# First modulation weights loaded in pairs of column blocks, first two products ordered by the pairs

### What is the reference?

```python
c_act = jax.nn.silu(c)
mod = (c_act @ w_ada[l] + b_ada[l])[:, None, :]          # (1024) @ (1024 x 6144)
sh1, sc1, g1, sh2, sc2, g2 = jnp.split(mod, N_MOD, axis=-1)
h = rmsnorm(x, norm1_g[l]) * (1 + sc1) + sh1
y, ... = mixer(h, ...)                                   # begins with z = h @ w_in
x = x + g1 * y
h = rmsnorm(x, norm2_g[l]) * (1 + sc2) + sh2
x = x + g2 * (jnp.square(jax.nn.relu(h @ w_ff1[l])) @ w_ff2[l])
```

### What was edited?

The first 8 column blocks are loaded in 4 pairs: each of a pair's two transfers brings 256 columns (runs of 1 KB in memory) where it brought 128 (runs of 512 B), and a pair fills two neighbouring slots, so it can be loaded only when both are free. `modulate_cols` reads its half of the pair by a stride. The order of the issues follows. TensorE takes the steps of the two first products from two tables (`WITH_COLS`, `AFTER_COLS`) instead of a fixed distance behind the columns; in a step the product of the low weight half with `hhi` stands as it did, between the other two. ScalarE and VectorE take their steps in an order that makes the low half of a row next to its high half; GpSimd makes the low weights of the second unit after one row of samples instead of two.

```diff
@@ -106,13 +106,11 @@
 ADA = MROUNDS * KD
 ADA_AFTER = {1: 4, 2: 4, 3: 3, 4: 3, 5: 2}
-COLS_AHEAD = 3
+WITH_COLS = {2: [(0, 0)], 3: [(0, 1)], 4: [(0, 3)], 5: [(1, 1)], 6: [(0, 4)], 7: [(0, 5)]}
+AFTER_COLS = {3: [(0, 2), (1, 0)], 5: [(1, 2), (1, 3)], 7: [(1, 4), (1, 5), (0, 6), (0, 7), (1, 6), (1, 7)]}
 TAPS = {"ga": (19, 18, 9), "u": (4, 4), "v": (7, 7, 2), "gc": (5, 5, 2), "gb": (5, 5, CK + 1)}
-LAG = 2
 HT = 262
@@ -349,6 +347,10 @@
             slot = q % ADA_SLOTS
             return span((YAB_AT, FFW_AT)[slot // 2] + slot % 2 * 2048, 2048)
+        def ada_pair(k):
+            return span((YAB_AT, FFW_AT)[k // 2 % 2], 4096).rearrange("p (k m n) -> p k m n", k=KD, m=2)
         def piece(i, h, p):
@@ -621,17 +623,18 @@
             def load_ada(q):
-                if q >= ADA_SLOTS:
-                    sp.wait_ge(ada_used, q - ADA_SLOTS + 1)
-                dst = ada(q)
                 if q < KD:
+                    if q >= ADA_SLOTS:
+                        sp.wait_ge(ada_used, q - ADA_SLOTS + 2)
                     for m in range(2):
-                        sp.dma_start(dst.rearrange("p (k m n) -> p k m n", k=KD, m=2)[:, :, m, :],
-                                     w_ada[0, :, m * D + q * P:m * D + (q + 1) * P].rearrange("(k p) n -> p k n", p=P)
+                        sp.dma_start(ada_pair(q)[:, :, m, :],
+                                     w_ada[0, :, m * D + q * P:m * D + (q + 2) * P].rearrange("(k p) n -> p k n", p=P)
                                      ).then_inc(ada_loaded[q % ADA_SLOTS], 16)
                 else:
                     b, k = q // KD, q % KD
-                    sp.dma_start(dst, w_ada[0, k * P:(k + 1) * P, b * 2048:(b + 1) * 2048]
+                    free = q - ADA_SLOTS
+                    sp.wait_ge(ada_used, free + 1 if free >= KD else free // 2 * 2 + 2)
+                    sp.dma_start(ada(q), w_ada[0, k * P:(k + 1) * P, b * 2048:(b + 1) * 2048]
                                  ).then_inc(ada_loaded[q % ADA_SLOTS], 16)
             for i in range(KD):
@@ -647,12 +650,12 @@
             sp.dma_start(taprow[:], conf_w.rearrange("l a n -> (l a n)").rearrange("(c p) -> c p", p=P)
                           ).then_inc(vec_loaded, 16)
             load_ada(0)
-            load_ada(1)
             load_w(0)
             load_ada(2)
-            load_ada(3)
             load_w(1)
-            for q in range(4, KD + ADA_SLOTS):
+            load_ada(4)
+            load_ada(6)
+            for q in range(KD, KD + ADA_SLOTS):
                 load_ada(q)
             q = KD + ADA_SLOTS
             for u in range(2, U_FF):
@@ -880,7 +883,7 @@
             link(nc.gpsimd.tensor_tensor(hs[:], xT[:, :, T:N], wk[0][:, T:N].unsqueeze(1).broadcast_to([P, KD, S]),
                                          ALU.mult))
             for k in range(KD):
-                if k == LAG:
+                if k == 1:
                     low(1, 1, 8)
                 pool.wait_ge(gains_ready, k + 1)
                 sample_h(A1, 0, k, k + 1)
@@ -1072,14 +1075,23 @@
             spread_copy(1, CHUNK_AT["norm1"], 1)
             spread_copy(1, CHUNK_AT["norm1"], 2)
             cols_to_rows(1)
-            for k in range(KD):
-                if k + 1 < KD:
-                    cols_bias(k + 1)
-                h_high(k)
-                if k + 2 < KD:
-                    cols_to_rows(k + 2)
-                if k == 1:
-                    high_of(1)
+            cols_bias(1)
+            h_high(0)
+            cols_to_rows(2)
+            h_high(1)
+            cols_bias(2)
+            cols_to_rows(3)
+            high_of(1)
+            h_high(2)
+            cols_bias(3)
+            h_high(3)
+            for k in range(4, KD):
+                cols_to_rows(k)
+                if k % 2:
+                    h_high(k - 1)
+                cols_bias(k)
+                if k % 2:
+                    h_high(k)
             def ya_high(c):
                 n = CHUNK_AT[("ya", c)]
@@ -1561,9 +1573,10 @@
                 if k == 0:
                     dve.wait_ge(rstd_ready, NT)
                 h_pre(k)
+                if k == 1:
+                    h_low(0)
                 if k:
-                    h_low(k - 1)
-            h_low(KD - 1)
+                    h_low(k)
@@ -2251,27 +2264,21 @@
                                                     stop=(i == len(blocks) - 1 and w is wlo))
                 return last
-            def products_of_two(u0, outs, ahead, before):
-                for step in range(KD + LAG + ahead):
-                    before(step)
-                    for j in range(2):
-                        k = step - ahead - LAG * j
-                        if not 0 <= k < KD:
-                            continue
-                        if k == 0:
-                            low_made(pe, u0 + j)
-                        for w, x in ((whi, hhi), (wlo, hhi), (whi, hlo)):
-                            if j == 0 and w is whi:
-                                pe.wait_ge(hhi_ready if x is hhi else hlo_ready, k + 1)
-                            for t in range(NT):
-                                last = nc.tensor.matmul(outs[j][:, t, 0:TW], w[:, (u0 + j) % 2, k, :],
-                                                        x[:, k, t * TW:(t + 1) * TW],
-                                                        start=(k == 0 and w is whi and x is hhi),
-                                                        stop=(k == KD - 1 and x is hlo))
-                        if k == KD - 1:
-                            last.then_inc(psum_full, 1)
+            def cols_step(j, k, out):
+                if k == 0:
+                    low_made(pe, j)
+                if j == 0:
+                    pe.wait_ge(h_sample_ready, k + 1)
+                for w, x in ((whi, hhi), (wlo, hhi), (whi, hlo)):
+                    if j == 0 and w is whi:
+                        pe.wait_ge(hhi_ready if x is hhi else hlo_ready, k + 1)
+                    for t in range(NT):
+                        last = nc.tensor.matmul(out[:, t, 0:TW], w[:, j, k, :], x[:, k, t * TW:(t + 1) * TW],
+                                                start=(k == 0 and w is whi and x is hhi),
+                                                stop=(k == KD - 1 and x is hlo))
+                if k == KD - 1:
+                    last.then_inc(psum_full, 1)
             def tiles_in_turn(out, slot, blocks, hi, lo):
@@ -2361,19 +2368,23 @@
                                            ident[0:S, 0:S])
             last.then_inc(psum_full, 1)
             def ada_ready(q):
-                loads = sum(2 if p < KD else 1 for p in range(q % ADA_SLOTS, q + 1, ADA_SLOTS))
-                pe.wait_ge(ada_loaded[q % ADA_SLOTS], 16 * loads)
+                first = q % ADA_SLOTS
+                if q < KD:
+                    pe.wait_ge(ada_loaded[first // 2 * 2], 32 * (q // ADA_SLOTS + 1))
+                else:
+                    loads = len(range(KD + first, q + 1, ADA_SLOTS)) + (4 if first % 2 == 0 else 0)
+                    pe.wait_ge(ada_loaded[first], 16 * loads)
             def modulate_cols(k):
                 ada_ready(k)
                 if k:
                     pe.wait_ge(mod_rows, k)
-                src = ada(k)
+                src, h = ada_pair(k // 2 * 2), k % 2 * P
                 for kk in range(KD):
                     j = kk % 4
-                    last = nc.tensor.matmul(modps[32 * j:32 * j + 32, 0:2 * P], cT[:, kk, :],
-                                            src[:, kk * 2 * P:(kk + 1) * 2 * P], start=(kk < 4), stop=(kk >= 4),
+                    last = nc.tensor.matmul(modps[32 * j:32 * j + 32, 0:2 * P].rearrange("p (m n) -> p m n", m=2),
+                                            cT[:, kk, :], src[:, kk, :, h:h + P], start=(kk < 4), stop=(kk >= 4),
                                             tile_position=(0, 32 * j), skip_group_check=True)
                 last.then_inc(ada_used, 1)
@@ -2406,19 +2417,6 @@
                 for q in range(4):
                     last = nc.tensor.transpose(tps[:, q * P:(q + 1) * P], wk[1][:, q * P:(q + 1) * P], ident[:])
                 last.then_inc(tps_full, 1)
-            def next_cols(step):
-                if 1 <= step <= KD:
-                    transpose_cols(step - 1)
-                if step < KD:
-                    modulate_cols(step)
-            def cols_and_sample(step):
-                if step > 1:
-                    next_cols(step)
-                if 0 <= step - COLS_AHEAD < KD:
-                    pe.wait_ge(h_sample_ready, step - COLS_AHEAD + 1)
             s = KD
             for u in range(U_FF):
@@ -2441,9 +2439,16 @@
                     spread(1, CHUNK_AT["norm1"], 1)
                     spread(1, CHUNK_AT["norm1"], 2)
                     modulate_cols(1)
+                    transpose_cols(1)
                     freed(n - 2)
                     freed(n - 1)
```

(8 more changed lines are left out.)

### What did one profiled run look like?

How to read it: one execution, slowest core, us unless ns; L and a number is a source line. 1 busy time by engine, 2 the same in 40 slices (tenths; PEclk the granted TensorE clock), 3 DMA queues, 4 the chain that set the end, 5 groups by cost and what they waited for, 6 DMA issues and landing times.

```text
span 1049.3 us, 19258 instructions
## 1 busy us (share of the span) xinstructions
PE 1020.7 (97%) x7811; PEld 992.0 (95%) x7811; DVE 827.0 (79%) x1188; ACT 436.6 (42%) x640; POOL 233.7 (22%) x248
## 2 busy tenths in 40 slices
PE   6899999999999999999999999999999999999998
PEld 5687899999999989999999999999999999999997
DVE  5677799984577878776777677689988988988866
ACT  6441223212356456555545554564342433433222
POOL 3620000000001400000000000044554555555500
PEclk8899999999999999999999999999999999999999
DMA  9979843342335722644444534488546445424313
GB/s 277 311 248 354 243 99 81 89 104 60 82 82 163 201 60 102 186 154 144 152 140 132 178 113 154 152 270 239 158 133 180 131 140 160 127 82 173 130 41 123
DMA packets 118258, 161.21 MB, mean 154 GB/s; under 512 B 6953, under 2 KB 80120, under 8 KB 116105
## 3 DMA queue, kind: packets, MB, share of 16 engines
q1 hardware_dynamic: 112279, 146.26, 43.9%
q0 software_dynamic: 5808, 13.17, 6.8%
q10 hardware_dynamic: 82, 0.55, 0.2%
HBM read 110.41 MB, written 37.44 MB: 141 GB/s over the span
## 4 chain that ended last, share of the span: by engine, by line
PE 88%; DVE 4%; DMA 2%; SPq 2%; issue 2%; ACT 1%; POOL 0%; POOLq 0%; DVEq 0%; ACTq 0%
PE banks L2507 30%; PE banks L2624 24%; PE banks L2249 24%; PE banks L2664 3%; PE banks L2269 2%; DMA plain<-in_w_ada 1%; SPq L629 1%; PE banks L2397 1%; DVE split L2068 1%; DMA plain<-in_w_in 1%; PE banks L2375 1%; PE banks L2693 0%; DVE xT L2112 0%; PE banks L2281 0%; DVE xT L2115 0%
## 5 line engine op out<-in xcount | busy, mean ns | idle before, releaser
L2507 PE MATMUL banks<-split 128*128 128x262 f32 x2688 | 331.4, 285 | 4.7 <-issue 1.7
L2507 PEld LDWEIGHTS banks<-split 128*128 128x128 f32 x2688 | 328.7, 190 | 6.9 <-issue 2.9
L2624 PE MATMUL banks<-split 128*128 128x258 f32 x2352 | 283.3, 283 | 3.3 <-DVE xT L2112 1.6
L2624 PEld LDWEIGHTS banks<-split 128*128 128x128 f32 x2352 | 282.6, 189 | 3.9 <-issue 2.1
L2249 PEld LDWEIGHTS banks<-split 128*128 128x128 f32 x1629 | 256.8, 188 | 5.1 <-issue 3.4
L2249 PE MATMUL banks<-split 128*128 128x344 f32 x1629 | 260.8, 321 | 0.4 <-DMA split<-plain 0.4
L954 POOL TENSOR_TENSOR split<-plain,split 128x512 fp32r<-128x512 f32 x98 | 149.0, 1545 | 445.5 <-ACT split L1213 445.5
L1213 ACT ACTIVATE split<-plain 128x1024 fp32r<-128x1024 f32 x120 | 112.6, 949 | 170.2 <-PE banks L2624 138.4
L2115 DVE TENSOR_TENSOR xT<-xT,banks 128x516 f32<-128x516 f32 x180 | 123.1, 686 | 28.0 <-PE banks L2624 23.1
L1606 DVE SCALAR_TENSOR_TENSOR plain<-plain 128x1023 f32<-128x1023 f32 (+14 forms) x90 | 114.2, 1269 | 2.9
L2068 DVE TENSOR_TENSOR split<-plain,split 128x524 fp32r<-128x524 f32 x106 | 96.8, 918 | 2.2 <-ACT split L1305 1.9
(11 more groups left out here) (264 smaller groups left out, 809.4 us busy)
## 6 DMA issues: line engine op xcount, KB each, us to landing
plain<-hid_home SPq DMA_DIRECT2D x106, 262.0 KB, 3.5
hid_home<-xT SPq DMA_DIRECT2D x102, 262.0 KB, 3.5
plain<-in_w_ff SPq DMA_DIRECT2D x18, 1024.0 KB, 6.5
plain<-in_w_ada SPq DMA_DIRECT2D x16, 1024.0 KB, 7.9
plain<-in_w_ff SPq DMA_DIRECT2D x56, 256.0 KB, 3.8
plain<-in_w_in SPq DMA_DIRECT2D x17, 512.0 KB, 4.5
plain<-in_w_ada SPq DMA_DIRECT2D x16, 512.0 KB, 7.0
split<-plain POOLq DMA_DIRECT2D x15, 512.0 KB, 4.5
```

The source lines that it names most:

```text
L2507: last = nc.tensor.matmul(banks[:, bank + t, 0:width], weight(p, w, i), operand(p, x, pieces[n], t, width), start=(p in FIRST_OF_CHAIN and ...
L2624: last = nc.tensor.matmul(banks[:, bank + t, 0:QT], weight(p, h, 2 * kb + jj), halves(queue_piece(e, x))[:, t, 0:QT], start=(p in FIRST_OF ...
```

### What were the times without the change?

| | |
|---|---|
| median of 3 runs | 1051.17 us (1050.27 to 1053.32) |
| profiled execution: its own time, and its span | 1051.17 us, 1049.3 us |
| TensorE (PE) busy | 1020.7 us, 97% |
| VectorE (DVE) busy | 827.0 us, 79% |
| ScalarE (ACT) busy | 436.6 us, 42% |
| share of TensorE in the chain that ended last | 88% |

### Did it help?

Run time went up by 1.4%.

The kernel became slower: the median went from 1051.0 to 1066.0 us (4 runs each), a ratio of 1.0142 with a 95% interval of 1.0101 to 1.0182. The profiled execution took 1064.2 us, its span is 1062.3 us against 1049.3.

A forecast was written before the change was run, and what follows sets the result against it. It took the sync queue to bound the kernel up to about 30 us and TensorE from 37 to 69.9 us. Of 3 us gained about 2 stay: 1051.2 - 2 = 1049.2 us, range 1045.5 to 1052.3.

The forecast's parts named there:

- The loads become faster, the first unit's weights come 1.7 us sooner: Sync queue at the beginning: the 2.1 MB ahead of the weights take about 6.2 us at 340 GB/s, not 7.9 at 265.
- The first product starts near 36 us: TensorE, beginning: the first product follows the third column block, waits only for the first row, and starts near 36, before 39.09 us.
- Of the 3 us gained there, 2 stay: TensorE, two first products: one column block moves behind the first product, costing 1.0 us, so about 2 of 3 us stay.
- The new order leaves VectorE time between a transpose and the product: VectorE, rows of h: the new order was expected to leave time between a transpose and its row's product; no size given.
- What is gained reaches the end, since TensorE carries 88% of the chain: Whole kernel: TensorE carries 88% of the chain, so the 2 us should reach the end, 1051.2 to 1049.2 us.
- Strongest way to the other side: pair transfers no faster, waits for the second and third pair, 1054 us: Loads: pairs no faster, TensorE waits some 3 us for the second pair and again for the third; slower overall had 0.11.

### Why was the prediction wrong?

1049.2 us was predicted, 1066.0 measured. The main cause is the new order of the work, not the loads: the new order with the old loads took 1.0155 times the time of before, the pair loads with the old order 1.0017 times. The order touches the beginning, where two products (the first two units of the input projection) use each of 8 rows of h as the rows are made. In the profile it costs in two places. TensorE waits 5.83 us for the samples of the second row (the part of the row for the 8 sample tokens, made by GpSimd), and the two products end 7.5 us later. Behind them it waits 4.90 us, before 0.35, for the low halves of the third unit's weights, and then runs the next product partly at the slow clock (0.79 of full speed from 86 to 93 us), 12.96 us for 11.62.

- *The loads become faster, the first unit's weights come 1.7 us sooner.* The size was right: 333 GB/s for 268, and the weights landed at 28.4 us, 1.4 us sooner. (The rows it read run from 234 to 361 GB/s, not 280 to 345.) The worth was not: the first column block of modulation weights now waits for 2 MB where it waited for 1, and began at 26.97 us instead of 24.2. ScalarE no longer waits for the weights, but 3.60 us for that block.
- *The first product starts near 36 us.* Right: 36.08 us. The faster loads had no part in it, since it started at 36.11 us with the old loads and the new order.
- *Of the 3 us gained there, 2 stay.* This is the step that failed: the two products end 7.5 us later, not 2 us sooner. It took the first product's start for the start of gapless work, and never followed the second row through the helper engines. GpSimd now makes the second unit's low weights before that row's samples. Those weights wait for ScalarE's high weights at 40.2 us, which stand behind the copy of the fourth column block. With GpSimd's low weights put back behind two rows, as before, and the rest of the change kept, the kernel took 1066.1 us, the wait having moved to the third row (4.77 us); with them behind three rows that wait went, the products ended at 70.6 us, and the ratio was 1.0120.
- *The new order leaves VectorE time between a transpose and the product.* Wrong for the last rows. Each row now runs high half, then low half, before the next begins, 4.1 us a row (starts at 65.86 and 69.94 us). The last row's low half ended at 73.85 us and set the end of the first unit, 2.7 us before the second unit's end instead of 4.2.
- *What is gained reaches the end, since TensorE carries 88% of the chain.* The share hid a wait that was close to appearing. The third unit's weights can be split only after the first unit, and the transfer that makes their low half was already waited for 0.35 us. With 1.4 us less between the ends of the two units this transfer is issued 0.62 us ahead of four loads of 1 MB (later modulation weights, released right behind the two products), before 2.05 us ahead, and took 8.0 us instead of 4.9. With GpSimd's low weights behind three rows, letting the first unit end sooner brought TensorE's wait for this transfer to 0.34 us and the ratio from 1.0120 to 1.0049; holding the four loads back until the transfer had landed brought 1.0055 instead.
- *Strongest way to the other side: pair transfers no faster, waits for the second and third pair, 1054 us.* The pairs were faster, and in the changed kernel TensorE waits for none but the first. With the pair loads alone and the old order it did wait 1.74 us for a later pair, but the kernel took 1053.2 us, against 1052.1 before in the same runs.

What stays open: no run had TensorE's new order without the new order of ScalarE and VectorE, so the two are not told apart. Of the 0.5% that both repaired kernels still lose, the profiles show where, and no run takes it further apart: when the first unit ends sooner, the two products still end 4.9 us later than before, and the span is 4.3 us longer; with the loads held back they end 1.2 us later, and the wait and the slow clock behind them still cost 2.2 and 1.5 us of 5.8. The timed runs with the low weights after three rows (median 1063.8 us) lay above their profiled execution (1059.5 us), so the profile shows less than they lost. Slow clock that the profiles do not catch may be part of it, which is not shown: the other three executions of the change had a mean granted clock of 0.984 to 0.986, the profiled one 0.992.

### What carries over to other kernels?

When a product is moved forward, follow the second and third piece of its input through every helper engine's queue, not only the first: a helper that makes something not yet needed ahead of something needed at once stalls the rest, here for 5.8 us. When two products share their rows, how long the first ends before the second is the lead for whatever reuses its buffers; keep that lead, and look at which transfers the end releases beside the one that is waited for. A larger transfer at a higher rate can still delay the first piece that could have been used by itself, here from 24.2 to 27.0 us.

### What did the runs show of the hardware?

The same accumulating transfer of 0.5 MB landed 4.6 us after its issue when four loads of 1 MB were held back, 4.9 us when their issue began 2.05 us behind its own, and 8.0 us when it began 0.6 us behind. So 1.4 us of order cost 3.1 us of landing.

With the low weights after three rows, a gap of 4.89 us in TensorE was followed by a granted clock of half (1.2 of 2.4 GHz) from 78 to 84 us, and the next product took 14.04 us for 11.62; in the windows view the clock is the number ahead of the last two:

```profile
78.00:84.00 6.00, 4.92 (x17) 4.92 (x18) 5.82 (x6) 0.00 (x0) 0.00 (x0) 0.50 1.03 311
```

The Trainium skill (TensorE: Matmul & The Clock Gate, Part 1: The HAM clock gate) names 1.2 GHz as the idle and 2.4 GHz as the busy state; this row agrees. So this wait was paid twice, with 4.5 us for the wait (4.89 for 0.35) and 2.4 us for the clock behind it. Not every wait is: in the changed kernel with the four loads held back a wait of 1.64 us at the same place left the clock at 1.00 from 78 to 84 us and the product at 11.62 us. Behind the wait of 5.83 us for the samples the changed kernel's clock was 0.65 from 45.5 to 54 us, and nine products took 2.95 us where nine later ones take 1.68.
